# Scattering expert outputs with two-part products instead of full fp32 ones

## The diff under test

The transposed permutation is now made 0/1 (Sign of the old one), in fp32r, and the sum of its row gives each slot's gate. ScalarE writes the high part of the gated expert output, VectorE the low part, and the scatter multiplies the permutation by both parts. The two parts lie in a buffer that the dense layer used before. Some semaphores are merged to make room for new ones.

```diff
             def scatter(c, bank):
                 for h in range(2):
-                    pe.matmul(ps[:, bank + h, :], perm_t[:, c, :], e_y[:, h, :],
-                              start=True, stop=True).then_inc(comb_done, 1)
+                    pe.matmul(ps[:, bank + h, :], perm_t[:, c, :], ey_parts[:, 0, h, :],
+                              start=True, stop=False)
+                    pe.matmul(ps[:, bank + h, :], perm_t[:, c, :], ey_parts[:, 1, h, :],
+                              start=False, stop=True).then_inc(comb_done, 1)
...
                     if n == N_STEPS - 1:
+                        act.wait_ge(pgt_copied, item * 2 + 4)
                         for h in range(2):
-                            act.activation(e_y[:, h, :], ps[:, 6 + h, :], ACT.Copy).then_inc(ey_ready, 1)
+                            act.activation(ey_parts[:, 0, h, :], ps[:, 6 + h, :], ACT.Copy,
+                                           scale=slot_gate).then_inc(ey_high, 1)
...
                     if n == UPPED[3]:
                         act.wait_ge(pgt_done, item + 1)
-                        act.activation(perm_t, ps[:, 1, 0:NC * P].rearrange("p (c n) -> p c n", c=NC), ACT.Copy)\
-                            .then_inc(pgt_copied, 1)
+                        turned = ps[:, 1, 0:NC * P].rearrange("p (c n) -> p c n", c=NC)
+                        act.activation(gates_t, turned, ACT.Copy, accum_out=slot_gate).then_inc(pgt_copied, 1)
+                        act.activation(perm_t, turned, ACT.Sign).then_inc(pgt_copied, 1)
...
+            def ey_low_parts(before):
+                for h in range(2):
+                    dve.wait_ge(ey_high, before * 2 + (h + 1))
+                    dve.scalar_tensor_tensor(ey_parts[:, 1, h, :], ps[:, 6 + h, :], slot_gate,
+                                             ey_parts[:, 0, h, :].bitcast(F32), ALU.mult, ALU.subtract)\
+                        .then_inc(ey_low, 1)
...
+                    if n == N_STEPS - 1:
+                        ey_low_parts(item)
                     e_low(dve, n + 3, item)
```

More of the change, by code:

```diff
@@ L157, in trunk @@
             split_0 = second.enter_context(nc.sbuf_tensor("split_0", [P, 3, 2, HALF], F32R))
-        sb("work_front", 5120)
+        sb("work_front", 4096)
+        perm_t = parts("perm_t", NC, P)[:, :, :]
+        sb("gate_store", 768)
         act_parts = parts("act_parts", 2, 2, 2, T)
@@ L270, in trunk @@
         perm, perm_gate = e1.take(NC, P), e1.take(NC, P)
-        perm_t = e1.take(NC, P)
         e_silu, e_h = [e1.take(NB) for _ in range(2)], [e1.take(NB) for _ in range(2)]
-        e_y = e1.take(2, NB)
+        gates_t = Region(work_a[:, 4096 + NC * P:]).take(NC, P)
+        slot_gate = Region(work_a[:, 4096 + 2 * NC * P:]).take(1)
+        ey_parts = act_parts.rearrange("p a b i n -> p a (b i n)").rearrange("p a (h n) -> p a h n", h=2)
         g1 = Region(tables[:, 0:8192 - 2048])
@@ L304, in trunk @@
         lora_act = sem("loras_activated")
-        wl_done, al_done = sem("w_lora_done"), sem("a_lora_done")
+        lora_done = sem("lora_products_done")
         sig_ready, ga_ready = sem("sig_w_ready"), sem("gate_a_ready")
@@ L349, in trunk @@
         yc_ready, yd_ready = sem("yc_ready"), sem("yd_ready")
-        logits_done, router_max, router_exp = sem("logits_done"), sem("router_max"), sem("router_exp")
-        sel_ready, ranks_done, plan_ready = sem("selection_ready"), sem("ranks_done"), sem("plan_ready")
+        router_max, router_exp = sem("router_max"), sem("router_exp")
+        sel_ready, plan_ready = sem("selection_ready"), sem("plan_ready")
+        routed = sem("router_products_done")
         hi_ready, lo_ready = sem("expert_high_part_ready"), sem("expert_low_part_ready")
@@ L358, in trunk @@
         t_done, ht_hi, ht_lo = sem("expert_h_transposed"), sem("expert_ht_high_ready"), sem("expert_ht_low_ready")
-        ey_ready = sem("expert_y_ready")
+        ey_high, ey_low = sem("expert_y_high_part_ready"), sem("expert_y_low_part_ready")
         comb_done, comb_added = sem("scatter_done"), sem("scatter_added")
@@ L541, in pe_mix0 @@
                                  pm[0:64, 12, :], start=True, stop=True)
-            last.then_inc(wl_done, 1)
+            last.then_inc(lora_done, 1)
             for i in range(WT):
@@ L545, in pe_mix0 @@
                                  lora_wa[64:128, i * P:(i + 1) * P], pm[64:128, 12, :], start=True, stop=True)
-            last.then_inc(al_done, 1)
+            last.then_inc(lora_done, 1)
             pe.wait_ge(kksq_ready, 1)
@@ L727, in act_mix0 @@
                 act.activation(v_rows[:, c, :], ps[:, 4 + c, :], ACT.Gelu_apprx_tanh).then_inc(in_act, 1)
-            act.wait_ge(wl_done, 1)
+            act.wait_ge(lora_done, 1)
             act.wait_ge(mixed, 1)
@@ L734, in act_mix0 @@
             act.nop().then_inc(sig_ready, 1)
-            act.wait_ge(al_done, 1)
+            act.wait_ge(lora_done, 2)
             for i in range(WT):
@@ L1761, in pe_moe @@
                                      w_small[:, 1, j, :], start=j == 0, stop=j == KT - 1)
-            last.then_inc(logits_done, 1)
+            last.then_inc(routed, 1)
             pe.wait_ge(sel_ready, 1)
@@ L1768, in pe_moe @@
                                      start=i == 0, stop=i == len(terms) - 1)
-            last.then_inc(ranks_done, 1)
+            last.then_inc(routed, 1)
             def gather(q, bank):
@@ L1831, in body @@
                     if u == 0:
-                        pe.wait_ge(ey_ready, item * 2 + 2)
-                        pe.wait_ge(pgt_copied, item + 1)
+                        pe.wait_ge(ey_low, item * 2 + 2)
+                        pe.wait_ge(pgt_copied, item * 2 + 2)
                         scatter(0, 4)
@@ L1837, in body @@
                     if u == 4:
-                        pe.wait_ge(pgt_copied, item + 2)
+                        pe.wait_ge(pgt_copied, item * 2 + 4)
                     if u == 6:
@@ L1864, in pe_moe @@
             n_over = passes(pe, body)
-            pe.wait_ge(ey_ready, n_over * 2 + (NE * 2 + 2))
+            pe.wait_ge(ey_low, n_over * 2 + (NE * 2 + 2))
             scatter(0, 4)
@@ L1918, in dve_moe @@
             dve_norm(dve, order, 3, vec("g_ffn1"))
-            dve.wait_ge(logits_done, 1)
+            dve.wait_ge(routed, 1)
             order.then(dve.tensor_copy(logits, ps[:, 4, 0:NC * NE].rearrange("p (c e) -> p c e", c=NC)))
@@ L1946, in dve_moe @@
             order.mark(dve.tensor_tensor(gate_all[:, :, 0:NE], e_exp, along(den, NE), ALU.mult))
-            dve.wait_ge(ranks_done, 1)
+            dve.wait_ge(routed, 2)
             order.then(dve.scalar_tensor_tensor(rank_all[:, :, 0:NE],
@@ L2030, in body @@
                         xg_low(item + 1)
-            dve.wait_ge(pgt_copied, 1)
+            dve.wait_ge(pgt_copied, 2)
             n_over = passes(dve, body)
@@ L2050, in pool_moe @@
             order.then(pool.memset(moe, 0.0))
-            pool.memset(e_y, 0.0).then_inc(ey_ready, 2)
-            pool.memset(perm_t, 0.0).then_inc(pgt_copied, 1)
+            pool.memset(ey_parts.bitcast(F32), 0.0).then_inc(ey_low, 2)
+            pool.memset(perm_t.bitcast(F32), 0.0).then_inc(pgt_copied, 2)
         @block.sync
```

## The program it belongs to

```python
gates = jax.nn.softmax(top_vals, axis=-1)
...
ys = lax.map(expert_block, (xs, block_expert)).reshape(n_slots, d)
out = jnp.zeros((n + 1, d), h.dtype).at[slot_tok].add(ys * slot_gate[:, None])
```

## The kernel as it stood

| | |
|---|---|
| time, median of 3 runs | 1726.01 us (1721.92 to 1726.09) |
| span of the profiled execution | 1723.1 us (page) |
| TensorE busy (matmul) | 1597.1 us, 93% |
| VectorE busy | 1296.4 us, 75% |
| ScalarE busy | 944.5 us, 55% |
| chain that ended last | PE 85%, DVE 8%, ACT 2% |
| scatter L1783, from 720 to 1720 us | 64 matmul records, 30.0 us, 593 ns each |
| DMA, mean over the span | 248 GB/s |

### One profiled run, no edit

One profiled execution on the slowest core, in us unless ns is written; L12 is line 12 of the kernel. 1 busy time (PEld: TensorE's weight loads), 2 busy tenths in 40 slices (PEclk: granted clock), 3 DMA queues, 4 the chain that ended last, 5 costly groups with the idle time before them and its releaser, 6 DMA issues.

```text
span 1723.1 us, 22014 instructions
## 1 busy us (share of the span) xinstructions
PE 1597.1 (93%) x8306; PEld 1335.9 (78%) x8306; DVE 1296.4 (75%) x1077; ACT 944.5 (55%) x730; POOL 174.6 (10%) x125
## 2 busy tenths in 40 slices
PE   6988997999797576999999999999999999999996
PEld 6968957999776444788788788788788888887885
DVE  4695436954346945788888888898888888898887
ACT  4431124343311212576777777777777777777775
POOL 0026208900012311000000000000000000000000
PEclk9978998999988787899999999999999999999998
DMA  9200016565602115599999999999999999999993
GB/s 349 99 13 1 1 49 238 166 203 186 195 13 80 43 54 203 172 377 338 341 376 338 342 368 337 349 365 343 339 373 336 345 374 326 355 374 324 358 367 121
DMA packets 189343, 427.74 MB, mean 248 GB/s; under 512 B 6897, under 2 KB 49009, under 8 KB 174962
## 3 DMA queue, kind: packets, MB, share of 16 engines
q1 hardware_dynamic: 188434, 424.44, 68.9%
q0 software_dynamic: 576, 2.10, 0.4%
q10 hardware_dynamic: 288, 0.59, 0.1%
HBM read 426.05 MB, written 1.05 MB: 248 GB/s over the span
## 4 chain that ended last, share of the span: by engine, by line
PE 85%; DVE 8%; issue 3%; ACT 2%; POOL 1%; DMA 0%; DVEq 0%; ACTq 0%; SPq 0%; POOLq 0%
PE ps L1813 36%; PE ps L1805 16%; PE ps L1075 7%; PE ps L1269 3%; PE ps L432 3%; PE ps L1063 3%; PE ps L522 3%; PE ps L1776 2%; PE ps L1783 2%; PE ps L1790 2%; PE ps L612 1%; PE ps L628 1%; PE ps L626 1%; ACT split L1689 1%; DVE split L1036 1%
## 5 line engine op out<-in xcount | busy, mean ns | idle before, releaser
L1695 DVE TENSOR_TENSOR split<-ring,split 128x2048 fp32r<-128x2048 f32 x339 | 775.9, 2291 | 142.3 <-ACT split L1689 141.5
L1689 ACT ACTIVATE split<-ring 128x2048 fp32r<-128x2048 f32 x339 | 649.7, 1919 | 268.5 <-PE ps L1813 169.5
L1813 PE MATMUL ps<-split,xg_parts 128*128 128x512 f32 x2688 | 645.3, 396 | 4.5 <-DVE xg_parts L1969 4.5
L1813 PEld LDWEIGHTS ps<-split,xg_parts 128*128 128x128 f32 x2688 | 502.6, 189 | 117.3 <-issue 15.3
L1805 PE MATMUL ps<-split,ht_parts 128*128 128x512 f32 x1344 | 316.5, 391 | 0.0
L1805 PEld LDWEIGHTS ps<-split,ht_parts 128*128 128x128 f32 x1344 | 250.6, 188 | 51.2
L1036 DVE TENSOR_TENSOR split<-ring,split 128x2048 fp32r<-128x2048 f32 x33 | 95.7, 2903 | 64.5 <-ACT split L1031 64.5
L1075 PE MATMUL ps<-xn_parts,split 128*128 128x256 f32 x1056 | 131.4, 287 | 4.5 <-DVE xn_parts L412 3.9
L1075 PEld LDWEIGHTS ps<-xn_parts,split 128*128 128x128 f32 x1056 | 130.5, 195 | 5.9 <-DVE xn_parts L412 4.1
L1031 ACT ACTIVATE split<-ring 128x2048 fp32r<-128x2048 f32 x33 | 63.2, 1915 | 117.8 <-PE ps L1075 79.8
L1063 PE MATMUL ps<-split,act_parts 128*128 128x512 f32 x264 | 61.8, 390 | 0.3 <-DVE split L1036 0.3
(11 more groups left out here) (362 smaller groups left out, 1478.7 us busy)
## 6 DMA issues: line engine op xcount, KB each, us to landing
ring<-l_moe_w_gate_dram SPq DMA_DIRECT2D x114, 1024.0 KB, 5.2
ring<-l_moe_w_up_dram SPq DMA_DIRECT2D x113, 1024.0 KB, 5.5
ring<-l_moe_w_down_dram SPq DMA_DIRECT2D x112, 1024.0 KB, 5.3
ring<-l_w_in_dram SPq DMA_DIRECT2D x19, 1024.0 KB, 8.3
ring<-l_ffn_w_gate_dram SPq DMA_DIRECT2D x11, 1024.0 KB, 5.2
ring<-l_ffn_w_up_dram SPq DMA_DIRECT2D x11, 1024.0 KB, 5.2
ring<-l_ffn_w_down_dram SPq DMA_DIRECT2D x11, 1024.0 KB, 4.9
ring<-l_w_out_dram SPq DMA_DIRECT2D x4, 2048.0 KB, 12.0
```

The lines of the kernel that those rows point to most:

```text
L1689: act.activation(split[:, n % 3, 0, :], raw, ACT.Copy).then_inc(hi_ready, 1)
L1695: dve.tensor_tensor(split[:, n % 3, 1, :], raw, split[:, n % 3, 0, :].bitcast(F32), ALU.subtract).then_inc(lo_ready, 1)
L1813: last = pe.matmul(ps[:, 2 + 2 * (u % 2) + (kind == "up"), :], xg_parts[:, a, 4 * half + j, :], w[:, b, j, :], start=half == j == a == b == 0,
```

## On the chip

Faster: a run takes 0.66% less time than it did.

The changed kernel takes 1714.42 us (median of 4 runs, 1713.4 to 1714.81) against 1726.05 us before (4 runs, 1721.92 to 1726.74). The ratio is 0.9934, with a 95% interval of 0.9920 to 0.9948: faster by 0.66%, 11.6 us. The spans of the profiled executions are 1723.1 us before and 1711.6 us after, 11.5 us apart.

A forecast was written before the change was run, and what follows sets the result against it. The prediction took TensorE to bound the expert passes: 13.8 us saved on 16 scatters, less 1 us in the passes and 0.7 us at the end, about 12 us, giving 1714 us, between 1709 and 1720.

The forecast's parts named there:

- The size of a scatter: TensorE, expert passes: two fp32 products cost 1.77 us, four split products 0.91 us, saving 0.86 us per scatter.
- A loss of up to 0.15 us a pass: Expert passes: TensorE may wait this long for VectorE's split for the fourth step, 1 us in all.
- the step behind it: VectorE's added low parts make the fourth step's split end near 834.1 us, just when TensorE wants it (834.2).
- TensorE sets the pace: Expert passes: TensorE's matmul rows follow without a gap, so what it loses the kernel loses; 16 scatters save 13.8 us.
- The second reading of the permutation on ScalarE: ScalarE, expert passes: reading the turned permutation again, with a sum, takes about 0.6 us against 0.89 us idle.
- The rival: ScalarE: Sign's other table adds two 1.28 us loads a pass; none hidden, 20.5 us, 1734 us; slower given 0.06.
- The end: After the passes: low parts come ahead of VectorE's last split and the additions, 0.7 us later.
- its largest term: TensorE, expert passes: 0.86 us saved in each of 16 scatters, 13.8 us.
- The two losses: Up to 0.15 us a pass for the late fourth-step split, 1 us in all, and 0.7 us at the end.

## Review

### Why the prediction was right in its sum, and wrong in one of its steps

The main cause: the scatter of a pass's output became shorter on TensorE, which had almost no idle time in the expert passes (1.3 us in all before the change). In full fp32 a scatter took 1.77 us, in four two-part products it takes 0.91 us, and 16 of them inside the passes are worth 13.8 us. With the fp32 product put back alone, and all else of the change kept, the kernel took 1728.34 us and the kernel before 1726.47 us: the gain was gone. The Trainium skill, "FP8 and Floating Point Precision", section TensorE Precision Notes, says that true fp32 goes through the array in four passes; the trace agrees, as one fp32 matmul of 512 columns costs 1.77/2 = 0.885 us and one fp32r matmul of the same shape 0.227 us, 3.9 times less. Two products in place of four passes are the half that was saved.

- The size of a scatter, by the distance between starts less that of 24 products, was right to the hundredth: 0.86 us forecast, 7.21 - 6.35 = 0.86 us measured.
- A loss of up to 0.15 us a pass was forecast, 1 us in all. It was 0.22 us in seven passes, 1.5 us, and the step behind it failed: it was put down to VectorE's split of the weights for the fourth of a pass's 42 steps, which would come just in time. That split was in time. In the trace after, the pair of splits starts at 830.37 us, the first ends near 832.65, and the fourth step begins only at 829.58 + 0.91 + 2.72 = 833.21 us. The forecast let TensorE want that split at 834.2 us, in the times of the kernel before; that comes out if the products behind the fp32 scatter are taken to begin where the trace shows them (832.42 + 2.72 - 0.86 = 834.28 us); by the distances they begin at 831.10 + 1.77 = 832.87 us, so the split was wanted almost half a microsecond later. What TensorE did wait for is VectorE's addition of the second half of the scattered rows, at the end of a row of work without idle time; the turn, the transposition of a unit's hidden values, needs their PSUM bank. With these additions moved ahead of one split, the stretch from the first scatter of a pass to the products behind the turn fell from 13.31 to 13.09 us, as without a wait, and the kernel took 1712.73 us. That the loss forecast for one wait came near the loss by another is luck.
- That wait is also where this kind of gain ends. With half of the new scatter left out, another 0.91 us a pass on TensorE, the kernel took 1715.07 us, and the turn started 12.82 us after the first scatter, as before that edit (12.81). The row of work that limits it starts at the pass boundary and does not depend on the scatter. Its last real wait is the 0.77 us that VectorE waits for ScalarE's split, ahead of which ScalarE loads a table for 1.28 us (827.13 us), as it did before the change (828.65 us). What the passes would take without that load no run shows. So "TensorE sets the pace" held for the first 0.75 us of each scatter that was saved, and not for more.
- The second reading of the permutation on ScalarE, forecast to fit into idle time, did: the next split still waited 0.53 us for TensorE, 0.89 us before.
- The rival, that Sign would cost two more table loads in each pass, did not happen: there are 14 table loads in the stretch of the passes both before and after. The Trainium skill, "ScalarE activation tables: per-element evaluation and per-set limits", section What a function is on this engine, says that two functions of one set need no switch; the trace fits that: from the first Silu of a pass on, Copy, Sign and Silu follow one another with no load.
- The end was forecast 0.7 us later and is 0.49 us later, from the copy of the last output on: 18.24 us against 17.75. The low parts come ahead of VectorE's last split there, so that the first addition starts 1698.94 - 1693.36 = 5.58 us after the copy instead of 5.12.

The sum of 12 us against 11.6 us measured is near because its largest term was right. The two losses, one forecast 0.5 us too small and one 0.2 us too large, cancel in part.

### What to carry to other kernels

Work that is taken from the engine that sets the pace is worth its full time only until another engine's row, started at the same point, becomes the limit; before a second step of the same kind, add up that row from its last real wait to the place where the first engine needs its result. Sizes are best taken from distances between starts of repeated groups, and the start that the trace shows for a matmul is not the end of the one before it (832.42 us shown behind an fp32 scatter that by distances ended at 832.87).

### What the runs showed of the hardware

After the last pass TensorE waits 3.63 us for the low parts, and then its clock is lower. Before the change it waited 1.35 us for the plain copies:

```profile
1706.67 3.69 PE L1783 MATMUL ps<-work_a 128*128 128x512 f32 x8 [1.35 <-ACT work_a L1895]
```

By windows of the trace after (busy time and count of each engine, granted clock, share and rate of the DMA):

```profile
1690.00:1693.00 3.00, 3.00 (x15) 2.35 (x13) 3.00 (x2) 1.92 (x1) 0.00 (x0) 1.00 0.02 5
...
1697.00:1698.00 1.00, 1.00 (x3) 0.81 (x4) 1.00 (x1) 0.99 (x2) 0.00 (x0) 0.50 0.00 0
1698.00:1699.00 1.00, 1.00 (x4) 0.81 (x3) 1.00 (x2) 0.04 (x1) 0.00 (x0) 0.50 0.03 8
```

The granted clock is 0.50, 1.2 GHz (before the change it stayed at 1.00 through these last scatters, from 1706 to 1711 us), and the same products stand 0.43 us apart instead of 0.23:

```profile
1696.88 0.80 PE L1787 MATMUL ps<-act_parts,perm_t 128*128 128x512 f32 x1 [3.63 <-DVE act_parts L2017]
1697.47 0.63 PE L1789 MATMUL ps<-act_parts,perm_t 128*128 128x512 f32 x1
1697.90 0.63 PE L1787 MATMUL ps<-act_parts,perm_t 128*128 128x512 f32 x1
```

The fall does not come at a fixed place: with VectorE's additions moved, and the same wait of 3.63 us, the first of these products starts at 1696.45 us, and the granted clock was still 1.00 from 1696 to 1697 us and 0.50 only from 1698 us on. In the changed kernel the last two scatters hardly gained: they end 1699.95 + 0.39 - 1696.88 = 3.46 us after their start, 3.69 us before. It costs nothing here that the trace shows: VectorE's last split runs to 1696.74 + 2.28 = 1699.02 us, only then can the additions begin, and the one gap of 0.23 us between them stood there before the change too, when TensorE had long been done (the code makes VectorE wait for its own first additions there). With the fp32 product put back, the last eight records took 5.40 us behind the same wait (3.64 us), at a granted clock of 0.50 from 1711 to 1714 us, and the end came 1.85 us later than before, most of the 1725.7 - 1723.1 = 2.6 us by which its span exceeds the old one.

The copy of the output with a gate per slot as scale took 685 ns on ScalarE (mean of 16), the plain copy before the change 596 ns. The Trainium skill, "ScalarE: Activation LUTs", section What ACT_TABLE_LOAD costs, gives about 93 ns for each pointer operand; the trace shows 89 ns.
